# The last product of a two-block network with the roles of its operands exchanged: tokens stationary, 512 columns of the weight moving

## The chip, the cores and the metric

The kernel runs on one NeuronCore of a Trainium2 chip. The metric is the device time of one execution in microseconds (us). Every number below comes from the runs of the kernel before, or from one profiled execution of it.

## The reference, cut to what matters

The network is a first block of two layers and a second block that ends in a feed-forward part and a norm over the features. There are 256 tokens and 16 more in front of them (272 columns), 1024 features and 2816 hidden features. The change touches only the last lines: the product with `w_down` (2816 by 1024, in the kernel `w_ffn_out_2`), the sum with `h`, and the final `rmsnorm`. The output has the 256 tokens as rows.

```python
D_MODEL = 1024; D_FF = 2816; N_META = 16; EPS = 1e-6

def rmsnorm(x, w):
    xf = x.astype(jnp.float32)
    y = xf * lax.rsqrt(jnp.mean(xf * xf, axis=-1, keepdims=True) + EPS)
    return (y * w.astype(jnp.float32)).astype(x.dtype)

def conv_ffn(h, norm_w, w_in, conv_w, conv_b, w_down):
    u = rmsnorm(h, norm_w)
    hid = causal_dwconv(u @ w_in.astype(u.dtype), conv_w, conv_b)
    up, gate = jnp.split(hid, 2, axis=-1)
    return (jax.nn.silu(gate) * up) @ w_down.astype(h.dtype)

def second_block(...):
    ...
        h = h + valid_h * conv_ffn(h, norm_ffn_w[i], w_ffn_in[i], ffn_conv_w[i], ffn_conv_b[i], w_ffn_out[i])
    y = rmsnorm(h, norm_final_w)
    return y[:, BLOCK:]
```

## The kernel before

Everything in the kernel is held with the features on the 128 partitions and the tokens along the free axis: the state `H` is 128 x 8 x 272, the last hidden layer `FH`, `FL` is 128 x 22 x 256 (the 16 first tokens are left out there). Precision is kept by splitting: each operand is written as a high part rounded to float32r (`wh` of a weight, `FH` of the hidden layer) and a low part (`wl`, `FL`), and a product is the sum of three: high x high, high x low weight, low x high weight. In `gemm` the 128 x 128 block of the weight is the stationary operand (the first that `e.matmul` takes after the output), and the tokens, 256 to 274 columns, move. L969 is the product with `wh`, L971 the one with `wl`; with `FH`, L969 and L971 alternate, and with `FL` there is L969 alone.

The weights come from memory in units of up to 8 blocks of 128 rows by 256 columns (1 MB). SyncE issues one transfer for each unit into one of six buffers `raw` (L2684), as soon as the unit six earlier has been used. ScalarE rounds it to `wh` in four pieces of 512 columns (`high`, L1447), once the unit four earlier has been used; VectorE subtracts to get `wl` (`low`, L2132). Both do this three units ahead of TensorE (`LA = 3`), and the planner `Plan` fixes by counts where each piece stands in an engine's program. TensorE works through the units with waits on the semaphores of the pieces (`s_lo`), and signals the end of a unit (`s_unit`) or of an output bank (`s_acc`). Banks of PSUM are given out from a ring of pairs.

The last product is the group `fd`. Before, it has four groups of 256 output features; each takes three units (8, 8 and 6 blocks of rows). After each group VectorE adds two banks to `H` (`add_h`, L2434), and the steps of the final norm follow, woven into the next group's matmuls by the planner: ScalarE squares each block of `H` into `SQF` (L1432) and writes `FN`, the block scaled by the norm's weight (L1436); GpSimd adds the squares (L2535); TensorE transposes `FN` to tokens on partitions (L932, two transposes of 128 x 128 for each of 8 blocks, each pair after a wait on `s_fn`). After the last matmul the steps that are left run one after another: TensorE sums the squares over partitions by six products of one column with `mean1` (L1056 to L1059), ScalarE takes the root as exp(-0.5 ln(mean + eps)) (L1706, L1708), both engines scale the transposed banks into `OT` (L1713 on ScalarE, L2470 on VectorE, two quarters of the features each), and SyncE issues four transfers of `OT` to the output (L2688), each 256 tokens x 256 features, in the order VectorE, ScalarE, VectorE, ScalarE.

## Time and profile before

| what | value |
|---|---|
| median of 3 runs | 1648.15 us (1646.78 to 1651.79) |
| the profiled execution, its own time | 1651.67 us |
| its span in the profile | 1649.9 us |
| mean granted clock of TensorE in it | 0.993 of full speed |
| TensorE busy | 1609.8 us, 98% of the span |
| VectorE, ScalarE, GpSimd busy | 1119.6, 931.8, 164.5 us |

The profiled execution is one run of its own; 1.8 us of its time lie outside the span, and it is 3.5 us above the median of the runs. A busy share says how much of the span an engine had something in work, which does not tell whether the work was waited for.

### The profile page before, as it was taken

Reading aid. Unit: us, or ns where it says so; the run is one execution under the profiler, and the core shown is the slowest. Engines: PE = TensorE matmul, PEld = TensorE weight load, DVE = VectorE, ACT = ScalarE, POOL = GpSimd, SP = SyncE. Lnnn points to the kernel's source line nnn. Section 1 sums busy time; section 2 is a strip of 40 time slices with the busy share of each in tenths; the row PEclk is TensorE's granted clock in tenths of the full one; section 3 lists DMA queues with packets and bytes.
Section 4 is the critical chain, followed back from the end, with each engine's and each line's share of the span. In section 5 each row is a group of like instructions: output and inputs, shape, how many; then the busy total and the mean of one; then the engine's idle time right before and its main releaser. Section 6 shows DMA issues by size and latency. Waiting matters only on the chain.

```text
span 1649.9 us, 31659 instructions
## 1 busy us (share of the span) xinstructions
PE 1609.8 (98%) x12862; PEld 1562.9 (95%) x12862; DVE 1119.6 (68%) x2419; ACT 931.8 (56%) x2030; POOL 164.5 (10%) x161
## 2 busy tenths in 40 slices
PE   9999999999999999999999999999999989999998
PEld 9999999999999999999989999987898889999997
DVE  7555578786656877575378765676367876788862
ACT  5444365565435764465466543556675876566652
POOL 4000000000000000001100000102332643100000
PEclk9999999999999999999999999999999999999999
DMA  9555555555555555554265655733353335555551
GB/s 292 164 176 167 182 163 179 154 179 172 160 179 176 170 171 161 176 179 126 72 200 173 185 176 178 203 119 99 112 178 121 103 100 166 188 169 188 181 169 44
DMA packets 260257, 266.04 MB, mean 161 GB/s; under 512 B 4787, under 2 KB 259073, under 8 KB 260112
## 3 DMA queue, kind: packets, MB, share of 16 engines
q1 hardware_dynamic: 258576, 260.72, 50.1%
q0 software_dynamic: 1536, 3.29, 0.8%
q8 instruction: 102, 1.67, 0.4%
q14 instruction: 43, 0.35, 0.1%
HBM read 262.90 MB, written 1.09 MB: 160 GB/s over the span
## 4 chain that ended last, share of the span: by engine, by line
PE 85%; DVE 7%; ACT 6%; issue 1%; DVEq 0%; ACTq 0%
PE ps L969 53%; PE ps L971 26%; DVE wl L2132 2%; ACT wh L1447 1%; ACT SP L1248 1%; DVE CY L2220 1%; PE ps L733 1%; PE ps L576 0%; ACT EX L1388 0%; ACT EX L1385 0%; ACT EX L1384 0%; PE ps L753 0%; DVE R L1757 0%; DVE XC L1723 0%; DVE swMX L1918 0%
## 5 line engine op out<-in xcount | busy, mean ns | idle before, releaser
L2132 DVE TENSOR_TENSOR wl<-raw,wh 128x512 fp32r<-128x512 f32 (+1 forms) x968 | 640.7, 710 | 318.0 <-ACT wh L1447 312.2
L1447 ACT ACTIVATE wh<-raw 128x512 fp32r<-128x512 f32 (+1 forms) x1004 | 553.8, 612 | 197.7 <-PE ps L969 193.1
L969 PE MATMUL ps<-XH,wh 128*128 128x258 f32 (+3 forms) x2464 | 621.0, 288 | 4.0 <-ACT XH L1073 3.5
L971 PE MATMUL ps<-XH,wl 128*128 128x258 f32 (+3 forms) x2464 | 616.1, 286 | 0.0
L969 PEld LDWEIGHTS ps<-XH,wh 128*128 128x128 f32 x2464 | 468.1, 190 | 9.3 <-issue 6.5
L971 PEld LDWEIGHTS ps<-XH,wl 128*128 128x128 f32 x2464 | 467.4, 190 | 0.2
L969 PE MATMUL ps<-XL,wh 128*128 128x258 f32 (+3 forms) x2464 | 333.4, 287 | 0.1
L969 PEld LDWEIGHTS ps<-XL,wh 128*128 128x128 f32 x2464 | 315.2, 189 | 2.2 <-issue 1.4
L971 PE MATMUL ps<-HH,wl 128*128 128x272 f32 (+1 forms) x704 | 172.9, 283 | 0.0
L969 PE MATMUL ps<-HH,wh 128*128 128x272 f32 (+1 forms) x704 | 172.9, 284 | 0.0
L971 PEld LDWEIGHTS ps<-HH,wl 128*128 128x128 f32 x704 | 132.4, 188 | 0.0
L969 PEld LDWEIGHTS ps<-HH,wh 128*128 128x128 f32 x704 | 132.3, 188 | 0.0
L1497 ACT ACTIVATE HH<-SG 128x272 fp32r<-128x272 f32 (+1 forms) x88 | 35.8, 426 | 135.1 <-DVE SG L2177 96.4
L969 PE MATMUL ps<-HL,wh 128*128 128x272 f32 (+1 forms) x704 | 93.4, 284 | 0.0
L969 PEld LDWEIGHTS ps<-HL,wh 128*128 128x128 f32 x704 | 88.8, 188 | 0.0
L1479 ACT ACTIVATE SG<-SG,PB 128x256 f32<-128x256 f32 (+1 forms) x66 | 30.4, 508 | 56.5 <-DVE SG L2146 56.4
L2558 POOL TENSOR_TENSOR wl<-raw,wh 128x512 fp32r<-128x512 f32 x36 | 52.0, 1449 | 97.9 <-ACT wh L1447 97.9
L2598 POOL DMA_DIRECT2D R<-in_meta_tokens x1 | 0.5, 519 | 540.5 <-ACT KXH L1093 540.5
L2145 DVE COPY PB<-ps 128x1 f32<-128x1 f32 x156 | 23.5, 151 | 44.4 <-PE ps L969 41.7
L969 PE MATMUL ps<-FH,wh 128*128 128x256 f32 x176 | 43.0, 284 | 0.0
L971 PE MATMUL ps<-FH,wl 128*128 128x256 f32 x176 | 42.5, 281 | 0.0
L2198 DVE SCALAR_TENSOR_TENSOR R<-H,ps 128x272 f32<-128x272 f32 (+1 forms) x48 | 18.4, 425 | 31.4 <-PE ps L969 31.4
(448 smaller groups left out, 2113.9 us busy)
## 6 DMA issues: line engine op xcount, KB each, us to landing
raw<-in_ffn_wg SPq DMA_DIRECT2D x44, 1024.0 KB, 5.3
raw<-in_ffn_wu SPq DMA_DIRECT2D x44, 1024.0 KB, 5.4
raw<-in_w_in SPq DMA_DIRECT2D x33, 1024.0 KB, 5.3
raw<-in_ffn_wd SPq DMA_DIRECT2D x32, 1024.0 KB, 5.2
raw<-in_w_ffn_in SPq DMA_DIRECT2D x22, 1024.0 KB, 5.1
raw<-in_ffn_wd SPq DMA_DIRECT2D x16, 768.0 KB, 4.6
raw<-in_conv_w_in SPq DMA_DIRECT2D x12, 1024.0 KB, 5.2
raw<-in_kv_w SPq DMA_DIRECT2D x8, 1024.0 KB, 5.4
```

The source lines that it names most:

```text
L733: mm = e.matmul(PS[7][64 * par:64 * par + 64, n0:T], VN[0:rows_, n, gs], Pt[0:rows_, par, :], start=n == 0, stop=n == 2)
L969: mm = e.matmul(o, hi[:, k, c], xk, start=begin, stop=stop)
L971: e.matmul(o, lo[:, k, c], xk, start=False, stop=False)
L1248: e.activation(P2[0:n, par, c0:c1], P2[0:n, par, c0:c1], ACT.Exp, bias=NM[0:n, par, q:q + 1], accum_out=SM[0:n, par, q:q + 1])
L1447: e.activation(wh[u.n % NH][:, c], raw[u.n % NR][:, c], ACT.Copy).then_inc(s_hi, 1)
L1479: e.activation(sg[:, m, n0:T], sg[:, m, n0:T], ACT.Silu, bias=PB[:, 4 * (j % 2) + m:4 * (j % 2) + m + 1]).then_inc(s_sg, 1)
L1497: e.activation(HH[f][:, 2 * j + m, n0:T], sg[:, m, n0:T], ACT.Copy).then_inc(s_hh, 1)
L2132: e.tensor_tensor(wl[u.n % NR][:, c], raw[u.n % NR][:, c], wh[u.n % NH][:, c].bitcast(F32), ALU.subtract).then_inc(s_lo, 1)
L2145: e.tensor_copy(PB[:, p:p + 1], PS[G.b0 + m][:, n:n + 1])
L2198: e.scalar_tensor_tensor(out=R[:, k, n0:T], in0=H[:, k, n0:T], scalar=ALPHA if i in (1, 4) else 2 * ALPHA, in1=PS[b][:, c0:c0 + T - n0], o ...
L2220: e.scalar_tensor_tensor(out=dst[m][:, o:T], in0=PS[G.b0 + m][:, 0:T - o], scalar=pc("ssd_conv_w_2", 24 * (3 - o) + c + m), in1=dst[m][:, ...
L2558: e.tensor_tensor(wl[u.n % NR][:, c], raw[u.n % NR][:, c], wh[u.n % NH][:, c].bitcast(F32), ALU.subtract).then_inc(s_lop, 1)
```

## The change

The product `fd` is computed the other way round. The stationary operand is now a block of 128 hidden features by 128 tokens of `FH` or `FL`, and the moving one is 512 columns of a row block of the weight; the output is 128 tokens on partitions by 512 features, a full bank of PSUM, so that two halves of the tokens and two halves of the features fill four banks, which gather over the whole product. A weight unit has two row blocks by all 1024 columns (`Rows`, 11 units of 1 MB), in four pieces of 512 columns as before. `H` is brought into the four banks ahead of the product by 16 transposes (L969 of the kernel after), and the products are added on top of it (L984, L985, L986), so that `add_h` goes for this product, and with it `SQF`, `FN`, the sums on GpSimd, the 16 transposes of `FN` and the six products with `mean1`. The norm is done by token: ScalarE squares a bank of 512 features with the sum along the free axis as a second result (`accum_out`), for each half of the tokens twice, then mean and root on 128 x 1; the first half of the features is multiplied by the norm's weight on VectorE and by the root on ScalarE, the second half by both at once on VectorE. The weight of the norm, repeated on all partitions (`WB`, 128 x 1024), is loaded on GpSimd's queue while the product before is under way, and its row leaves the table of parameters that is loaded and transposed at the start (one transfer less, and one transpose of 120 instead of 128 columns). The output goes in four transfers of 128 tokens x 512 features.

```diff
+        self.cut = [slice(q * self.step * ncol, min(g, (q + 1) * self.step) * ncol) for q in range(self.npiece)]
+class Rows(Unit):
+    def __init__(self, n, src, kg, ncol, last):
+        super().__init__(n, src, kg, 2, ncol, kg == 0, last)
+        self.npiece = 4
+        self.split_at = {q: q for q in range(4)}
+        self.cut = [slice(k * ncol + c, k * ncol + c + ncol // 2) for c in (0, ncol // 2) for k in range(2)]
...
+    def pieces(self, u):
+        u.pool = self.pool
+        for q in range(u.npiece):
+            self.n_hi += 1
+            u.hi.append(self.n_hi)
+            if q in self.pool:
+                self.n_lop += 1
+                u.lo.append(("pool", self.n_lop))
+            else:
+                self.n_lo += 1
+                u.lo.append(("dve", self.n_lo))
+    def rows(self, name, src, kg, nk):
+        u = Rows(len(self.units), src[kg * 128:(kg + 2) * 128, :], kg, src.shape[1], kg + 2 == nk)
+        self.pieces(u)
+        self.n_unit += 1
+        u.done = ("unit", self.n_unit)
+        self.units.append(u)
+        self.groups[name] = Group(name, [u], 0, 6, self.n_acc, [], False)
...
-            OT, FN, SQF = sb(st2, "OT", [128, 2, D]), sb(st2, "FN", [128, 4, NO]), sb(st2, "SQF", [128, 3, NO])
+            OT, WB, SQJ, FS = (sb(st2, n, w) for n, w in (("OT", [128, 2, D]), ("WB", [128, D]), ("SQJ", [128, 512]),
+                                                         ("FS", [128, 8])))
...
-    P.ring, P.rate = (0, 2), 8
-    for j in range(4):
-        G = P.group(("fd", j), A["w_ffn_out_2"][0], KF, 256 * j, 2, two(s_h2, 8 + 2 * j), queue=4)
-    P.drain("last")
-    stat_bank, stat_free = 2 - G.b0, P.bank[2 - G.b0]
+    assert not P.pending
+    fd_pair = P.ring[(P.pair + 1) % 3]
+    fd_bank, fd_free = (6, 7, fd_pair, fd_pair + 1), (P.bank[fd_pair], P.bank[fd_pair + 1])
+    for j in range(KF // 2):
+        P.rows(("fd", j), A["w_ffn_out_2"][0], 2 * j, KF)
+    fd_acc = P.n_acc
...
-        for k in range(KD):
-            yield
-            b, i = 4 + k // 2, k % 4
-            e.wait_ge(s_fn, k + 1)
+    def pe_last(e):
+        e.wait_ge(s_rs, 8)
+        e.wait_ge(s_yb, 16)
+        e.wait_ge(s_h2, 8)
+        for t in range(2):
+            for half in range(2):
+                if t:
+                    e.wait_ge(*fd_free[half])
+                for k in range(4):
+                    n0 = NMETA + 128 * t
+                    e.matmul(PS[fd_bank[2 * t + half]][:, 128 * k:128 * k + 128], H[:, 4 * half + k, n0:n0 + 128],
+                             ident[:], is_transpose=True, start=k == 0, stop=False)
+        for j in range(KF // 2):
+            u = groups["fd", j].units[0]
+            hi, lo = wh[u.n % NH], wl[u.n % NR]
             for t in range(2):
-                c0 = 256 * t + 128 * (k % 2)
-                tr = e.transpose(PS[b][:, c0:c0 + 128], FN[:, i, 128 * t:128 * t + 128], ident[:])
-            tr.then_inc(s_lt, 1)
-            yield
+                for half in range(2):
+                    o = PS[fd_bank[2 * t + half]][:]
+                    for k in range(2):
+                        kk, q = u.kg + k, 2 * half + k
+                        if t == 0:
+                            e.wait_ge(s_lo, u.lo[q][1])
+                        if t == 0 and half == 0:
+                            e.wait_ge(s_hl, 88 + kk + 1)
+                        xh, xl = (x[:, kk, 128 * t:128 * t + 128] for x in (FH, FL))
+                        e.matmul(o, xh, hi[:, u.cut[q]], start=False, stop=False)
+                        e.matmul(o, xh, lo[:, u.cut[q]], start=False, stop=False)
+                        mm = e.matmul(o, xl, hi[:, u.cut[q]], start=False, stop=u.last and k == 1)
+                    if u.last:
+                        mm.then_inc(s_acc, 1)
+            if not u.last:
+                mm.then_inc(s_unit, 1)
...
-        gemms([("fd", j) for j in range(4)], x_fd)
-        side.run(at["last"])
-        e.wait_ge(*stat_free)
-        for t in range(2):
-            q, o = slice(128 * t, 128 * t + 128), PS[stat_bank][:, t:t + 1]
-            e.wait_ge(s_lacc, 5)
-            e.matmul(o, SQF[:, 0, q], mean1[:, 0:1], start=True, stop=False)
-            e.wait_ge(s_lsq, 8)
-            e.matmul(o, SQF[:, 1, q], mean1[:, 0:1], start=False, stop=False)
-            mm = e.matmul(o, SQF[:, 2, q], mean1[:, 0:1], start=False, stop=True)
-        mm.then_inc(s_ms, 1)
+        pe_last(e)
...
-            i = 1 + k % 2 if k else 0
-            e.wait_ge(s_h2, 8 + k + 1)
-            if k > 2:
-                e.wait_ge(s_lacc, k - 2)
-            e.activation(SQF[:, i, :], H[:, k, NMETA:T], ACT.Square).then_inc(s_lsq, 1)
-            yield
-            if k > 3:
-                e.wait_ge(s_lt, k - 3)
-            e.activation(FN[:, k % 4, :], H[:, k, NMETA:T], ACT.Copy, scale=pc("norm_final_w_2", k)).then_inc(s_fn, 1)
...
-        for j in range(4):
+        for j in range(KF // 2):
             group(("fd", j))
-            side.run(groups["fd", j].after)
-        side.run(at["last"])
-        e.wait_ge(s_ms, 1)
-        e.activation(LNV[:, 0:2], PS[stat_bank][:, 0:2], ACT.Ln, bias=cc[:, 1:2]).then_inc(s_lnv, 1)
-        e.wait_ge(s_lnv, 9)
-        e.activation(RS[:, 0:2], LNV[:, 0:2], ACT.Exp, scale=-0.5).then_inc(s_rs, 1)
-        e.wait_ge(s_rs, 9)
-        for b in (1, 3):
-            e.wait_ge(s_lt, 2 * b + 2)
-            for t in range(2):
-                e.activation(OT[:, t, 256 * b:256 * b + 256], PS[4 + b][:, 256 * t:256 * t + 256], ACT.Copy,
-                             scale=RS[:, t:t + 1]).then_inc(s_oa, 1)
+        for t in range(2):
+            for half in range(2):
+                n = 2 * t + half
+                e.wait_ge(s_acc, fd_acc + n + 1)
+                e.activation(SQJ[:], PS[fd_bank[n]][:], ACT.Square, accum_out=FS[:, n:n + 1]).then_inc(s_fsq, 1)
+                if half == 0:
+                    e.wait_ge(s_fsq, n + 1)
+                    e.activation(FS[:, 4 + t:5 + t], FS[:, n:n + 1], ACT.Identity, scale=1.0 / D,
+                                 bias=cc[:, 1:2]).then_inc(s_fse, 1)
+            e.wait_ge(s_fsq, 2 * t + 2)
+            e.wait_ge(s_fse, t + 1)
+            e.activation(LNV[:, t:t + 1], FS[:, 2 * t + 1:2 * t + 2], ACT.Ln, scale=1.0 / D,
+                         bias=FS[:, 4 + t:5 + t]).then_inc(s_lnv, 1)
+            e.wait_ge(s_lnv, 9 + t)
+            e.activation(RS[:, t:t + 1], LNV[:, t:t + 1], ACT.Exp, scale=-0.5).then_inc(s_rs, 1)
+            e.wait_ge(s_rs, 9 + t)
+            e.wait_ge(s_wm, t + 1)
+            e.activation(OT[:, t, 0:512], OT[:, t, 0:512], ACT.Copy, scale=RS[:, t:t + 1]).then_inc(s_oa, 1)
...
-        for j in range(4):
-            add_h(group(("fd", j)), j, NMETA)
-        side.run(at["last"])
-        e.wait_ge(s_rs, 9)
-        for b in (0, 2):
-            e.wait_ge(s_lt, 2 * b + 2)
-            for t in range(2):
-                e.tensor_scalar(OT[:, t, 256 * b:256 * b + 256], PS[4 + b][:, 256 * t:256 * t + 256], RS[:, t:t + 1],
-                                None, ALU.mult).then_inc(s_od, 1)
+        for j in range(KF // 2):
+            group(("fd", j))
+        e.wait_ge(s_wb, 16)
+        for t in range(2):
+            e.wait_ge(s_fsq, 2 * t + 1)
+            e.tensor_tensor(OT[:, t, 0:512], PS[fd_bank[2 * t]][:], WB[:, 0:512], ALU.mult).then_inc(s_wm, 1)
+            e.wait_ge(s_rs, 9 + t)
+            e.scalar_tensor_tensor(out=OT[:, t, 512:D], in0=PS[fd_bank[2 * t + 1]][:], scalar=RS[:, t:t + 1],
+                                   in1=WB[:, 512:D], op0=ALU.mult, op1=ALU.mult).then_inc(s_od, 1)
...
-                e.tensor_tensor(SQF[:, 0, :], SQF[:, 0, :], SQF[:, i, :], ALU.add).then_inc(s_lacc, 1)
...
+            if j == 2:
+                e.wait_ge(s_acc, groups["fu", 1].acc + 2)
+                nw = A["norm_final_w_2"]
+                e.dma_start(WB[:], bass.AP(tensor=nw.tensor, offset=nw.offset, ap=[[0, 128], [1, D]])).then_inc(s_wb, 16)
...
-        for b in range(4):
-            e.wait_ge(s_oa if b % 2 else s_od, 2 * (b // 2) + 2)
-            e.dma_start(out[0].rearrange("(t p) c -> p t c", p=128)[:, :, 256 * b:256 * b + 256],
-                        OT[:, :, 256 * b:256 * b + 256]).then_inc(s_out, 16)
+        for t in range(2):
+            for half, s in enumerate((s_oa, s_od)):
+                c = slice(512 * half, 512 * half + 512)
+                e.wait_ge(s, t + 1)
```

On TensorE, the place where the product `fd` begins. The names give the output, then the moving and the stationary operand; a wait stands in brackets. Before, the 258-column matmuls of the product ahead are followed at once by the first of 528 matmuls of 256 columns:

```order
L971 MATMUL ps<-XH,wl 128x258
L969 MATMUL ps<-XL,wh 128x258 x16
L969 MATMUL ps<-FH,wh 128x256 [waits w_lo,hh,ft]
L971 MATMUL ps<-FH,wl 128x256
L969 MATMUL ps<-FH,wh 128x256
L971 MATMUL ps<-FH,wl 128x256
```

In the kernel after, at the same place:

```order
L1027 MATMUL ps<-XH,wl 128x258
L1025 MATMUL ps<-XL,wh 128x258 x16
L969 MATMUL ps<-ident,H 128x128 [waits h2,yb,rs]
L969 MATMUL ps<-ident,H 128x128 x7
L969 MATMUL ps<-ident,H 128x128 [waits ft]
L969 MATMUL ps<-ident,H 128x128 x3
L969 MATMUL ps<-ident,H 128x128 [waits ft]
L969 MATMUL ps<-ident,H 128x128 x3
L984 MATMUL ps<-wh,FH 128x512 [waits hl,w_lo]
L985 MATMUL ps<-wl,FH 128x512
L986 MATMUL ps<-wh,FL 128x512
L984 MATMUL ps<-wh,FH 128x512 [waits hl,w_lo]
```

Sixteen transposes of `H` stand now ahead of the product, in three pieces with waits on `h2`, `yb`, `rs` and `ft`, and then matmuls of 512 columns with `FH` or `FL` stationary, 264 in all.

On ScalarE, from the last pieces of the weights to the end of the program. Before:

```order
L1447 ACTIVATE wh<-raw 128x512 [waits unit,raw3]
L1447 ACTIVATE wh<-raw 128x512 x2
L1432 ACTIVATE SQF<-H 128x256 [waits lacc,h2]
L1436 ACTIVATE FN<-H,PV 128x256 [waits lt]
L1432 ACTIVATE SQF<-H 128x256 [waits lacc,h2]
L1436 ACTIVATE FN<-H,PV 128x256 [waits lt]
L1432 ACTIVATE SQF<-H 128x256 [waits lacc,h2]
L1436 ACTIVATE FN<-H,PV 128x256 [waits lt]
L1432 ACTIVATE SQF<-H 128x256 [waits lacc,h2]
L1436 ACTIVATE FN<-H,PV 128x256 [waits lt]
L1706 ACTIVATE LNV<-ps,cc 128x2 [waits ms]
L1708 ACTIVATE RS<-LNV 128x2 [waits lnv]
```

After:

```order
L1482 ACTIVATE wh<-raw 128x512 x3
L1742 ACTIVATE SQJ,FS<-ps 128x512 [waits acc]
L1745 ACTIVATE FS<-FS,cc 128x1 [waits fsq]
L1742 ACTIVATE SQJ,FS<-ps 128x512 [waits acc]
L1749 ACTIVATE LNV<-FS 128x1 [waits fse,fsq]
L1752 ACTIVATE RS<-LNV 128x1 [waits lnv]
L1755 ACTIVATE OT<-OT,RS 128x512 [waits wm,rs]
L1742 ACTIVATE SQJ,FS<-ps 128x512 [waits acc]
L1745 ACTIVATE FS<-FS,cc 128x1 [waits fsq]
L1742 ACTIVATE SQJ,FS<-ps 128x512 [waits acc]
L1749 ACTIVATE LNV<-FS 128x1 [waits fse,fsq]
L1752 ACTIVATE RS<-LNV 128x1 [waits lnv]
```

The squares and `FN` of the last four blocks of `H` and the scaling of four bank halves have gone; in their place stand two equal chains of six, one for each half of the tokens, the first of them ahead of the second in the queue.

## Rows read from the trace of the kernel before

**Rows 1.** The page's first parts: busy time of the engines, granted clock by slice
```profile
PE 1609.8 (98%) x12862; PEld 1562.9 (95%) x12862; DVE 1119.6 (68%) x2419; ACT 931.8 (56%) x2030; POOL 164.5 (10%) x161
...
PEclk9999999999999999999999999999999999999999
```

**Rows 2.** Windows: us, busy and count of PE, PEld, DVE, ACT, POOL, PEclk, DMA
```profile
1574.45:1640.12 65.67, 64.49 (x542) 63.96 (x540) 28.85 (x50) 26.36 (x52) 3.98 (x5) 1.00 0.32 101
1640.12:1649.88 9.76, 2.22 (x17) 1.79 (x16) 2.41 (x6) 3.57 (x10) 0.00 (x0) 0.74 0.31 107
```

**Rows 3.** Costliest groups between 1574 and 1640 us, by form
```profile
L2132 DVE TENSOR_TENSOR wl<-raw,wh 128x512 fp32r<-128x512 f32 x36 | 23.7, 705 | 17.7 <-ACT wh L1447 17.1
L969 PE MATMUL ps<-FL,wh 128*128 128x256 f32 x176 | 22.8, 281 | 0.0
...
L1447 ACT ACTIVATE wh<-raw 128x512 fp32r<-128x512 f32 x36 | 20.3, 620 | 20.4 <-PE ps L969 20.4
...
L932 PE MATMUL ps<-ident,FN 128*128 128x128 f32 x12 | 2.4, 285 | 1.2 <-ACT FN L1436 1.2
```

**Rows 4.** Timeline of TensorE in the last product: start, us, instructions
```profile
1578.24 2.06 PE L969 MATMUL ps<-FL,wh 128*128 128x256 f32 x16
...
1583.93 2.06 PE L969 MATMUL ps<-FL,wh 128*128 128x256 f32 x16
```

**Rows 5.** The same of an earlier product with 272 columns
```profile
471.71 2.16 PE L969 MATMUL ps<-HL,wh 128*128 128x272 f32 x16
...
477.71 2.16 PE L969 MATMUL ps<-HL,wh 128*128 128x272 f32 x16
```

**Rows 6.** The same: plain float32 products, transposes, and a 512-column matmul
```profile
772.47 0.59 PE L672 MATMUL ps<-faPT,VM 128*128 128x256 f32 x2
772.90 0.59 PE L673 MATMUL ps<-faPT,VM 128*128 128x256 f32 x2
...
800.49 0.27 PE L626 MATMUL ps<-ident,faP 128*16 128x128 f32 x1
800.60 0.27 PE L627 MATMUL ps<-ident,faP 128*16 128x128 f32 x1
...
828.89 0.49 PE L950 MATMUL ps<-XH,ZR 8*128 8x512 f32 x1
829.31 0.39 PE L969 MATMUL ps<-OH,wh 128*128 128x256 f32 x1
```

**Rows 7.** Chain that ended last, 1639 us to the end: start, us, what
```profile
1640.15 0.43 DVE H L2434
...
1643.89 0.27 ACT LNV L1706
...
1644.19 0.21 ACT RS L1708
```

**Rows 8.** Timeline of all engines from 1644 us on
```profile
1644.43 1.66 DVE L2470 TENSOR_SCALAR OT<-ps,RS 128x256 f32<-128x256 f32 x4 [3.53 <-ACT RS L1708]
1645.33 2.00 SPq L2688 DMA_DIRECT2D out_y<-OT  x4
```

**Rows 9.** ScalarE by form over the whole span
```profile
L1447 ACT ACTIVATE wh<-raw 128x512 fp32r<-128x512 f32 x968 | 540.4, 619 | 193.9 <-PE ps L969 189.3 <-DMA raw<-in_ffn_wg 2.8 <-DMA raw<-in_ffn_wu 1.8
...
L1447 ACT ACTIVATE wh<-raw 128x256 fp32r<-128x256 f32 x36 | 13.4, 409 | 3.8 <-PE ps L969 3.8
...
L1713 ACT ACTIVATE OT<-ps,RS 128x256 f32<-128x256 f32 x4 | 1.6, 477 | 0.0
```

**Rows 10.** Timeline of ScalarE: an activation that accumulates, and the next
```profile
1177.09 0.51 ACT L1248 ACTIVATE SP<-SP,swNM 128x272 f32<-128x272 f32 x1
1177.50 0.19 ACT L1248 ACTIVATION_READ_ACCUMULATOR SP<-SP,swNM 128x1 f32 x1
1177.60 0.40 ACT L1248 ACTIVATE SP<-SP,swNM 128x144 f32<-128x144 f32 x1
```

**Rows 11.** The page's last part: weight transfers, us from issue to landing
```profile
raw<-in_w_ffn_in SPq DMA_DIRECT2D x22, 1024.0 KB, 5.1
```

## What the change does to the time: the prediction

> **What bounds the kernel now.** The reader should look first at the shares of the page: TensorE is busy 98% of the span, and its granted clock is at the full level (2.4 GHz) in every slice [rows 1]. So a change is worth what it takes from TensorE's own stream, or from the stretch at the end in which TensorE has nothing to do. Two windows part these [rows 2]. The last product runs from 1574.45 to 1640.12 us, 65.67 us, with TensorE busy for 64.49 of them; the tail from there to the span's end takes 9.76 us, with TensorE busy for 2.22.
>
> Inside the product, one unit of 48 matmuls of 256 columns takes 1583.93 - 1578.24 = 5.69 us [rows 4], 0.1186 us each. At 2.4 GHz, 256 columns are 0.1067 us, so 0.012 us of each matmul are something else. There are 3 x 176 = 528 such matmuls [rows 3], 62.6 us. The other 65.67 - 62.6 = 3.1 us are the twelve transposes of FN that stand within the product, and the 1.2 us for which TensorE waits on ScalarE for them [rows 3].
>
> The tail is a chain with no spare engine: VectorE adds at 1640.15, ScalarE has the logarithm at 1643.89 and the root at 1644.19, and the scaling ends at 1644.43 + 1.66 = 1646.09 [rows 7, 8]. The four output transfers are issued from 1645.33 on in 2.00 us, so one takes 0.5 us of SyncE's queue, the last is issued at 1646.83, and the span ends 3.05 us later.
>
> **The product itself.** 264 matmuls of 512 columns take the place of 528 of 256. The columns streamed are the same; what can change is the 0.012 us each. How it goes with the width decides the first term. The 272-column product has a unit in 477.71 - 471.71 = 6.00 us, 0.1250 each [rows 5], against 0.1133 of pure columns: again 0.012 more. So I take it as a cost of each matmul: 512 columns are 0.2133 + 0.012 = 0.225 us, the product 264 x 0.225 = 59.4 us, 3.2 us less. The bounds: from below, plain float32 products of 256 columns, two passes each and so 512 column steps, follow one another in 0.43 us for two, 0.215 each [rows 6]; that is 56.8 us, 5.8 less. From above, if the extra is in proportion to the columns (0.1186 x 2 = 0.237), 62.6 us, nothing gained. I choose 0.225 since two widths give the same constant, though they lie close together: the step from 256 to 272 is 0.0064 where a pure column rate gives 0.0067 and a proportional one 0.0074.
>
> The Trainium skill, page "TensorE: Matmul & The Clock Gate", section "Back-to-back issue gap", gives the warm gap as N / 2.4 + 2.5 ns. By it the estimate is 0.2158 us for 512 columns, 57.0 us for the product and 2.4 us below my sum. For 256 columns it gives 0.1092 where the row has 0.1186, so here the stream carries 0.009 us that this rule leaves out, and I don't take it as the likeliest.
>
> **What goes from and comes to TensorE beside it.** The 3.1 us of transposes and waits go. Sixteen transposes of H come in front. Transposes in a row are 0.11 us apart [rows 6], 1.8 us, and 0.1 for each change of kind (the first matmul behind one takes 0.39 where the mean is 0.28 [rows 3, 6]), 2.0 in all; at most the 2.4 / 12 = 0.2 each that those of FN are busy [rows 3], 3.2. Their waits are met long before: the banks belong to a group three back in the ring, read out during the two groups of 5.7 us that follow it. The product stretch is then 59.4 + 2.0 = 61.4 us, against 65.67: **4.25 us less**.
>
> **The engines that split the weights.** A unit now takes 24 x 0.225 = 5.4 us. VectorE needs four pieces of 0.705 = 2.8 us, ScalarE four of 0.620 = 2.5 us [rows 3], three units ahead; both lose the squares, FN and the adds. A transfer lands after 5.1 us [rows 11] and has about two units before ScalarE wants it. The new transfers have rows of 4 KB instead of 1 KB, which I cost at nothing; the cover ends only if a landing takes over 10.8 us. All four pieces of a unit are wanted in its first half (t = 0), not spread over it; they are ready a unit or more before. So nothing. The new load of WB is 0.5 MB, half of a unit's transfer, some 100 us ahead of its use; the same room of two units covers what it delays. One small transfer less at the start lies beside the first weights. Nothing for both.
>
> **The tail.** Each bank ends six matmuls, 1.35 us, after the one ahead. Call the end of the last E. ScalarE does the squares of 512 elements with a sum. From memory 512 take 0.619 and 256 take 0.409, and reading PSUM instead adds 0.07 (0.477 for 256) [rows 9]. Accumulating 272 elements keeps the engine for 1177.60 - 1177.09 = 0.51 us, with the sum written by 1177.69, 0.60 after the start [rows 10]; 240 more columns are 0.20, PSUM 0.07: 0.9 us until the result. Mean-and-eps on one column 0.25 (as the logarithm, 0.27, and the exponential, 0.21 [rows 7]), OT 0.62. The queue runs in order, and the second half's chain stands behind the first's: squares of bank 1 from E - 4.05 to -3.15, mean to -2.9; bank 2 from -2.7 to -1.8; logarithm and root to -1.3; OT to -0.7; bank 3 to +0.2, mean to +0.45; bank 4 to +1.35; logarithm and root to +1.85. So the last squares start 0.45 us late because of the chain ahead of them. Then OT on ScalarE ends at +2.5 and VectorE's last operation (512 wide from PSUM, 0.705 + 0.05) at +2.6. SyncE issues the third transfer at +2.5 and the last at +3.0; with the 3.05 us of before the end is at E + 6.05, against 9.73 (1649.88 - 1640.15): **3.7 us less**. Bounds: 4.6 less if the squares take 0.7 and the last landing is quicker with half the bytes in flight; 3.2 less if each new operation costs 0.1 more.
>
> **Sum.** 4.25 + 3.7 = 7.95 us. The profiled execution took 1651.67 us, so 1643.7 for one like it; the median of the runs is 3.5 us below that, and from it the change gives 1648.15 - 7.95 = **1640.2 us**.
>
> **Rivals.**
> (b) The extra is hidden behind a long matmul and 512 columns cost 0.215: 10.6 saved, 1637.6 us. For it: the plain products' 0.215. Against: their weights change less often, and 272 columns hide no more than 256 do.
> (c) The extra goes with the columns, 0.237: 3.2 us of gain go, 1643.4 us. For it: only the closeness of the two widths. It falls just at the bound of 0.3% (4.9 us), which is about what a measurement of this kernel can tell from no change.
> (d) On the other side: a float32r matmul of 512 columns streams at half the rate. The one such row has 0.42 us from its start to the next (L950) [rows 6], which is 512 columns at 1.2 GHz. 264 x (0.42 - 0.225) = 51.5 us more, 1691.7 us. It decides as soon as a matmul takes over 0.225 + 7.95 / 264 = 0.255 us. Against it: that row's own duration is 0.49; half rate would need 0.43 and the 0.17 that a 256-column row has beyond its columns (0.28 - 0.107), 0.60. 0.213 + 0.17 and a load of 0.11 that stood in the open are 0.49, as recorded; it has 8 rows of contraction where its neighbours have 128, and the gap is then that of a change of kind.
> (e) The tail moves but doesn't shrink: the chain on ScalarE or the landing of the output takes up the gain. 4.25 us remain, 1643.9. For it: two chains in one queue. Against: seven dependent steps between matmul end and output become four.
> (f) The pieces come late: at 0.7 us of wait in each of 11 units the gain is gone, 1648 us, and slower beyond. The room of two units speaks against it.
> (g) Matmuls of 512 columns overlap each other in part, below one column a cycle. If 512 took no longer than the 0.1186 that 256 take now, the product would be 31.3 us, 28.1 less than my sum, 1612.1 us. The rows have 0.463 ns per column at 256 and 0.42 for the plain ones, none below 1 / 2.4 GHz, so hardly a chance. The same section of the Trainium skill names about 131 ns as the sustained spacing at N = 512 (34.6 us for the product, an estimate by that page); no row here comes near it.
>
> **How the numbers follow.** Chances: my sum (spacing of 0.220 to 0.230 and a tail gain over 3 us) 0.51, (b) 0.19, (c) 0.14, (d) 0.03, (e) 0.07, (f) 0.03, (g) 0.01, anything else 0.02. Predicted is the first, 1640.2 us. The range is from the low bound of the product with a good tail, 1636.8, to (c) and (e) with half a microsecond of the runs' own spread, 1644.5; outside are (d), (f), (g) and the rest, with the edges of the other cases. Faster by over 0.3% (below 1643.2 us): my sum, (b), (g), a third of (c) and (e): 0.78. Within 0.3%: the rest of (c) and (e), half of (f): 0.16. Slower: (d), half of (f), the rest: 0.06.
>
> **What would show it.** In the profile after: units of 24 matmuls 5.4 us apart (5.2 in (b), 5.7 in (c), over 6.1 in (d)); sixteen transposes within 2 us and no wait of TensorE for ScalarE in the product; the product over in 61.4 us; squares of about 0.7 us with the sum's row behind, the last pair starting some 0.4 us after the last matmul; the last transfer issued 3 us after it and the end 6 us after it. A wait of TensorE on `wl` or of ScalarE on `raw` in the product would prove (f); a spacing outside 0.215 to 0.237, or a table load between the squares and the logarithm, would make the prediction wrong.

## The result, and the profile of the kernel after

The kernel after takes 1641.33 us (median of 5 runs, 1640.87 to 1642.96), the kernel before 1649.68 us (median of 5, 1646.78 to 1651.79). The ratio is 0.9954 with a 95% interval of 0.9943 to 0.9964: 7.6 us less, 5.9 to 9.4 (the two medians lie 8.35 apart). Forecast were 1640.2 us and 7.95 us less, from a base of 1648.15; with the base of 1649.68 that the five runs give, the same 7.95 make 1641.7. The profiled execution of the kernel after took 1641.67 us, with a span of 1639.8.

The page has TensorE busy 98% of the span as before [rows 1]. A 9 in the row of the granted clock says 0.9 or more; that it is full in the last product is shown by the 1.00 of the window below:

```profile
PE 1603.6 (98%) x12586; PEld 1545.0 (94%) x12586; DVE 1116.8 (68%) x2411; ACT 927.9 (57%) x2024; POOL 161.3 (10%) x156
...
PEclk9999999999999999999999999999999999999999
```

The two stretches of [rows 2], now parted at the end of the last matmul's columns (1634.35 + 0.23 = 1634.58); the columns are us, then busy time and count of PE, PEld, DVE, ACT, POOL, then PEclk, DMA share and GB/s:

```profile
1571.49:1634.58 63.09, 63.09 (x282) 51.29 (x280) 26.79 (x46) 25.35 (x50) 0.00 (x0) 1.00 0.29 101
1634.58:1639.80 5.22, 0.16 (x1) 0.00 (x0) 1.44 (x2) 2.09 (x6) 0.00 (x0) 0.78 0.52 201
```

From the first transpose of H to there it is 63.09 us, against 65.67: 2.6 less, where 4.25 were forecast. The tail is 5.22 us against 9.76: 4.5 less, where 3.7 were forecast. Together 7.1 of the 7.95. The profile before had its last product start at 1574.45, this one at 1571.49; those 2.96 us lie ahead of the last product, where the change adds the load of `WB` and takes out one small transfer (see the repeated profile below).

The timeline of TensorE where the new product begins, and its last matmul:

```profile
1571.49 1.91 PE L969 MATMUL ps<-ident,H 128*128 128x128 f32 x16
1573.15 0.48 PE L984 MATMUL ps<-wh,FH 128*128 128x512 f32 x1
1573.47 0.39 PE L985 MATMUL ps<-wl,FH 128*128 128x512 f32 x1
...
1634.35 0.40 PE L986 MATMUL ps<-wh,FL 128*128 128x512 f32 x1
```

The 16 transposes take 1573.15 - 1571.49 = 1.66 us, and the first matmul behind them 0.09 more than the rest. From the second matmul (1573.47) to the last (1634.35) are 262 steps of 0.2324 us. That is the number of the forecast that was off: 0.225 there. Nothing waits; the groups of the product and of the engines that split the weights [rows 3]:

```profile
L984 PE MATMUL ps<-wh,FH 128*128 128x512 f32 x88 | 34.8, 396 | 0.0
L986 PE MATMUL ps<-wh,FL 128*128 128x512 f32 x88 | 34.7, 395 | 0.0
...
L2173 DVE TENSOR_TENSOR wl<-raw,wh 128x512 fp32r<-128x512 f32 x36 | 22.4, 686 | 19.7 <-ACT wh L1482 19.7
L1482 ACT ACTIVATE wh<-raw 128x512 fp32r<-128x512 f32 x36 | 19.6, 619 | 19.3 <-PE ps L986 19.3
```

ScalarE's idle time of 19.3 us is spent waiting for TensorE, as the 20.4 before, and no row has TensorE waiting for anyone. The end of the kernel on ScalarE (start, us, what), where [rows 7, 8] had the chain of before:

```profile
1634.61 0.29 ACT L1745 ACTIVATE FS<-FS,cc 128x1 f32<-128x1 f32 x1
1634.81 0.58 ACT L1742 ACTIVATE SQJ<-ps 128x512 f32<-128x512 f32 x1
1635.29 0.19 ACT L1742 ACTIVATION_READ_ACCUMULATOR SQJ<-ps 128x1 f32 x1
1635.51 0.29 ACT L1749 ACTIVATE LNV<-FS 128x1 f32<-128x1 f32 x1
1635.84 0.20 ACT L1752 ACTIVATE RS<-LNV 128x1 f32<-128x1 f32 x1
1636.07 0.72 ACT L1755 ACTIVATE OT<-OT,RS 128x512 f32<-128x512 f32 x1
```

and on VectorE and SyncE:

```profile
1636.07 0.75 DVE L2511 SCALAR_TENSOR_TENSOR OT<-ps,RS,WB 128x512 f32<-128x512 f32 x1 [0.77 <-ACT RS L1752]
1636.82 0.81 SPq L2725 DMA_DIRECT2D out_y<-OT  x2
```

The squares of the last bank start at 1634.81, 0.23 us after the end of its columns. The row of their sum ends at 1635.29 + 0.19 = 1635.48, and the logarithm starts at 1635.51, 0.70 us after the squares did. The last output operation ends at 1636.82, the last transfer is issued at about 1637.2, and the span ends 2.6 us later.

### The profile page after: what moved, and what is told of

Same layout as the page of the kernel before. It is cut to its first block, busy times and chain, and to the rows that moved or that the text cites. A ratio compares the mean times of both kernels' runs of the same rounds, so it can differ in the third digit from the quotient of the medians.

```text
span 1639.8 us, 31087 instructions
## 1 busy us (share of the span) xinstructions
PE 1603.6 (98%) x12586; PEld 1545.0 (94%) x12586; DVE 1116.8 (68%) x2411; ACT 927.9 (57%) x2024; POOL 161.3 (10%) x156
## 4 chain that ended last, share of the span: by engine, by line
PE 85%; DVE 7%; ACT 6%; issue 1%; ACTq 0%; DVEq 0%
PE ps L1025 51%; PE ps L1027 25%; DVE wl L2173 2%; PE ps L985 1%; PE ps L986 1%; PE ps L984 1%; ACT wh L1482 1%; ACT SP L1294 1%; DVE CY L2261 1%; PE ps L764 1%; ACT EX L1434 1%; ACT EX L1431 0%; PE ps L607 0%; ACT EX L1430 0%; PE ps L784 0%
## 5 line engine op out<-in xcount | busy, mean ns | idle before, releaser
L2222 DVE TENSOR_TENSOR HL<-SG,HH 128x272 fp32r<-128x272 f32 (+1 forms) x88 | 36.3, 433 | 4.5 <-ACT HH L1532 0.9
L984 PE MATMUL ps<-wh,FH 128*128 128x512 f32 x88 | 34.8, 396 | 0.0
```

Source lines behind the costliest of these rows:

```text
L984: e.matmul(o, xh, hi[:, u.cut[q]], start=False, stop=False)
L2222: e.tensor_tensor(HL[f][:, 2 * j + m, n0:T], sg[:, m, n0:T], HH[f][:, 2 * j + m, n0:T].bitcast(F32), ALU.subtract).then_inc(s_hl, 1)
```

## The experiments

Every profile below is read in the same two stretches. E is the last matmul's start and the 0.23 us of its columns.

**The kernel before once more.** No edit.

> The kernel before once more, unchanged, for a second profile of it. The profile that the forecast was read from took 1651.67 us, and up to the start of the last product it was 2.96 us longer than the profile after, in a part that the change does not touch. If that was the clock of that execution (its granted clock fell between 1240 and 1360 us where the other's did not), a second profile of the same program has the last product starting at another time, near 1571.5 to 1574.5 us, and the product and the tail again at 65.7 and 9.8 us. If the unchanged part were really slower in the program before, it starts at 1574.5 again.

```profile
1639.24 0.75 DVE L2434 TENSOR_TENSOR H<-H,ps 128x256 f32<-128x256 f32 x2 [15.39 <-PE ps L969]
...
1643.51 1.66 DVE L2470 TENSOR_SCALAR OT<-ps,RS 128x256 f32<-128x256 f32 x4 [3.52 <-ACT RS L1708]
1644.42 2.00 SPq L2688 DMA_DIRECT2D out_y<-OT  x4
```

The last product starts at 1573.55 and not 1574.45; from there to the first row above are 65.7 us, and from it to the end of the span (1649.0) 9.76. The two stretches are the same to 0.03 us, and the part ahead of them moves with the clock. In windows of 10 us the granted clock is below full in all three profiles between 1070 and 1120 us; beyond that, it is so in the profile before from 1240 to 1260, 1330 to 1340 and 1350 to 1360 (0.83 to 0.94), in this one at 1120 to 1130 and from 1330 to 1360, in the profile after from 1340 to 1360 alone. Added up over all windows, what is missing to the full clock is 8.5 us in both profiles of the kernel before and in that of the next experiment, which has the kernel after's program up to here: their last products start at 1574.45, 1573.55 and 1573.86. It is 5.1 us in the profile after and in those of the third transfer on ScalarE's queue and of the three together: 1571.49, 1570.78 and 1570.60. So at the same clock both programs come to the last product at the same time within about 1 us, and no cost or gain of the change is seen there. Whether the clock falls less often with the change, these profiles do not tell, and some of the difference between the 7.1 us of the stretches and what the runs give may be that.

**Columns cut in two.**

```diff
-                        e.matmul(o, xh, hi[:, u.cut[q]], start=False, stop=False)
-                        e.matmul(o, xh, lo[:, u.cut[q]], start=False, stop=False)
-                        mm = e.matmul(o, xl, hi[:, u.cut[q]], start=False, stop=u.last and k == 1)
+                        c0 = u.cut[q].start
+                        for x, w, end in ((xh, hi, False), (xh, lo, False), (xl, hi, u.last and k == 1)):
+                            for c in (0, 256):
+                                mm = e.matmul(o[:, c:c + 256], x, w[:, c0 + c:c0 + c + 256], start=False,
+                                              stop=end and c > 0)
```

> The kernel after, with each matmul of 512 columns cut in two of 256: the same layout, the same units and tail, 528 matmuls. This is the width alone. Theory A (fixed cost): each at 0.1186 us, the product at 62.6 us against 61.4, time 1.2 us up, 1642.5; with a special cost of weights as moving operand of 0.0075 per 512 columns it is 0.1224 each and 64.6 us, 3.2 us up. Theory B (by column): 0.1186 each, 1.2 us up. If the width were worth what I forecast, 3.2 us, the time would be 1644.5.

1644.22 us (median of 6 runs), a ratio to the kernel before of 0.9966, 0.9954 to 0.9979. By the medians alone this is 2.9 us over the kernel after, and nearer to the 1644.5 of the last sentence than to 1642.5. But its runs spread from 1642.05 to 1645.97 with the clock, and runs with the same mean granted clock lie closer to those of the kernel after: 1642.05 against 1641.01 to 1641.67 at 0.996, and 1643.40 against 1642.96 at 0.995 (at 0.997, one run of each, 1643.02 against 1640.87). The product itself decides. The profile, with two matmuls in a row of the timeline, begins

```profile
1573.86 1.91 PE L969 MATMUL ps<-ident,H 128*128 128x128 f32 x16
...
1575.84 0.40 PE L987 MATMUL ps<-wl,FH 128*128 128x256 f32 x2
```

and its last pair starts at

```profile
1638.02 0.40 PE L987 MATMUL ps<-wh,FL 128*128 128x256 f32 x2
```

(1638.02 - 1575.84) / 524 = 0.1187 us for 256 columns, the product 62.7 us against 61.4: the width alone is worth 1.3 us, not 3.2. The spacing of 256 columns is that of the old layout [rows 4], so at this width which operand is the weight does not matter.

**Spacing by width, by type and by bank.** Ahead of the transposes stand eight loops such as

```diff
+        for i in range(32):
+            e.matmul(PS[6][:, 0:320], FH[:, i % 8, 0:128], ff[:, 0:320], start=True, stop=True)
```

> The kernel after, with stretches of matmuls ahead of the transposes of H that only measure; their results are overwritten. Each has 32 in a row with FH as both operands and the stationary block changed every time: float32r with 256, 320, 384, 448 and 512 columns into one bank, 512 columns into two banks in turn, bfloat16 with 512 columns, and 16 of plain float32 with 512. Theory A (a cost of 0.012 us for each matmul, and something else in the new product that made its 512 columns 0.2325 instead of 0.225): 0.119, 0.145, 0.172, 0.199, 0.225 us apart. Theory B (most of the extra goes with the columns, on the line through 0.1186 at 256 and 0.2325 at 512): 0.119, 0.147, 0.176, 0.204, 0.2325. Theory C (the same bank written many times in a row costs 0.0075 each): the stretch with two banks is at 0.225 and the one with a single bank at 0.2325; A and B see no difference between them. If the extra is one of float32r, bfloat16 with 512 columns stands at 0.215 to 0.22; if it is one of the array or the load, at 0.2325 too.

The profile, one row for each loop. The spacing is the difference between two starts by 32; the stretch behind the last one began at 1626.95.

```profile
1571.06 3.99 PE L967 MATMUL ps<-FH 128*128 128x256 f32 x32
1574.89 4.86 PE L969 MATMUL ps<-FH 128*128 128x320 f32 x32
1579.58 5.71 PE L971 MATMUL ps<-FH 128*128 128x384 f32 x32
1585.13 6.77 PE L973 MATMUL ps<-FH 128*128 128x448 f32 x32
1591.74 7.46 PE L975 MATMUL ps<-FH 128*128 128x512 f32 x32
1599.04 7.41 PE L977 MATMUL ps<-FH 128*128 128x512 f32 x32
1606.30 7.08 PE L980 MATMUL ps<-FH 128*128 128x512 bf16 x32
1613.22 13.90 PE L983 MATMUL ps<-FH 128*128 128x512 f32 x32
```

256 to 512 columns: 0.120, 0.147, 0.173, 0.207, 0.228; two banks in turn 0.227; bfloat16 0.216; plain float32 0.429 for each of its 32 records, two for one matmul. The forecast's fixed cost (theory A) fits four of the five widths (0.0130, 0.0132, 0.0134 and 0.0148 above the pure columns; 448 has 0.0199), and theory C is out. But no stretch has the product's 0.2324: something in the product was not in the stretch.

**Where the operands lie.** The same with one thing changed at a time.

> The kernel after, with eight measuring stretches ahead of the transposes of H, to find what parts the 0.2281 us of a float32r matmul of 512 columns in the first probe from the 0.2325 in the product. Each has 32 or 33 matmuls of 512 columns with one thing changed: (1) as in the first probe, FH stationary in 8 blocks and the same 512 columns of FH moving, each matmul its own sum; (2) one sum over all 32; (3) the moving columns changed each time; (4) the stationary block the same each time; (5) another tile (XH) moving; (6) XH stationary and FH moving; (7) the product's pattern FH, FH, FL stationary with XH moving, one sum; (8) as 5 with 256 columns. Theory A (one fixed cost of each float32r matmul, whatever it reads): all of 1 to 7 within 0.2281 and 0.229, 8 at 0.119. Theory D (where the moving columns or the stationary block lie matters): those of 5, 6 or 7 at 0.2325. Theory E (adding into a bank costs more than writing it): 2 and 7 at 0.2325. If reloading a changed block is the cost, 4 is lower than the rest, near 0.216.

```profile
1570.16 7.45 PE L967 MATMUL ps<-FH 128*128 128x512 f32 x32
...
1591.95 7.42 PE L973 MATMUL ps<-FH 128*128 128x512 f32 x32
1599.21 7.62 PE L975 MATMUL ps<-XH,FH 128*128 128x512 f32 x32
1606.67 7.60 PE L977 MATMUL ps<-FH,XH 128*128 128x512 f32 x32
```

Stretches 1 to 4 (the second and third start at 1577.45 and 1584.70) are 0.228, 0.227, 0.227 and 0.227: adding into a bank, other moving columns, or a stationary block that stays the same change nothing. Stretch 5, FH stationary and XH moving, has (1606.67 - 1599.21) / 32 = 0.233, stretch 6, the other way round, 0.232, and stretch 7 (33 matmuls from 1614.10 to 1621.80) 0.233. No other engine was at work from 1584.70 on, so the 0.006 us between stretches 3 and 4 and stretches 5 to 7 are not what another engine's work costs. Theory D holds: 512 columns cost 0.006 us more when the operands lie in different tiles, as they do in the product.

> The kernel after, with eight measuring stretches of 32 float32r matmuls each, to follow what the second probe showed: 512 columns are 0.2268 us apart with both operands in FH and 0.233 with one in FH and one in XH. (1 to 4) FH stationary and XH moving with 256, 320, 384 and 448 columns; (5) both in FH, 256 columns, with no other engine at work; (6) both in FH but 16 KB apart, 512 columns; (7) FH stationary, XL moving, 512; (8) both in XH, 512. If in different tiles the extra goes with the columns, 1 to 4 lie on the line from 0.1188 at 256 to 0.2331 at 512: 0.147, 0.176, 0.2045; if it is a step above some width, they follow 0.119 + 0.417 ns a column (0.1455, 0.172, 0.199) up to the step. If being in one tile is what matters, 6 and 8 are at 0.227 and 7 at 0.233; if it is the distance between the operands, 6 is at 0.233 like the rest. 5 separates the two laws at 256: 0.1135 if the same-tile stream is cheaper by its columns there too, 0.119 if a fixed part rules.

```profile
1573.25 4.00 PE L967 MATMUL ps<-XH,FH 128*128 128x256 f32 x32
1577.09 4.87 PE L969 MATMUL ps<-XH,FH 128*128 128x320 f32 x32
1581.79 5.79 PE L971 MATMUL ps<-XH,FH 128*128 128x384 f32 x32
1587.42 6.68 PE L973 MATMUL ps<-XH,FH 128*128 128x448 f32 x32
1593.94 3.99 PE L975 MATMUL ps<-FH 128*128 128x256 f32 x32
1597.76 7.44 PE L977 MATMUL ps<-FH 128*128 128x512 f32 x32
1605.05 7.63 PE L979 MATMUL ps<-XL,FH 128*128 128x512 f32 x32
1612.51 7.54 PE L981 MATMUL ps<-XH 128*128 128x512 f32 x32
```

The last stretch ended at 1619.88. In different tiles 256 to 448 columns are 0.120, 0.147, 0.176 and 0.204, and 512 (the seventh row, XL moving) 0.233: each 64 columns add 0.027 to 0.029 us, where 64 columns at 2.4 GHz are 0.0267. So the extra grows with the columns, from 0.013 at 256 to 0.020 at 512, theory B, on the line drawn ahead of the run. Within FH, 256 are 0.119 (fifth) and 512 are 0.228 even 16 KB apart (sixth): there the extra is 0.013 to 0.0145 at both. Both in XH (eighth) is 0.230, between the two. What of the place makes the difference, the tile or an address, these runs do not settle. Nor does the difference hold at every width: 448 columns within FH had 0.207 in the first probe, and here, in different tiles, 0.204.

**Banks in turn.** All four pieces of a unit are waited for, then the two halves of the features alternate:

```diff
-                for half in range(2):
-                    o = PS[fd_bank[2 * t + half]][:]
-                    for k in range(2):
...
+                    for x, w, end in ((xh, hi, False), (xh, lo, False), (xl, hi, u.last and k == 1)):
+                        for half in range(2):
+                            mm = e.matmul(PS[fd_bank[2 * t + half]][:], x, w[:, u.cut[2 * half + k]], start=False,
+                                          stop=end)
```

> The kernel after, with the matmuls of a unit in an order by which two banks are written in turn, instead of six times in a row each. Theory C (the same bank in a row costs): spacing 0.225 instead of 0.2325, the product 2 us shorter. Theories A and B: 0.2325 as before, the product the same within 0.2 us. The last two banks end together then, so that the tail starts for both at once and may be up to 1 us longer.

From the second pair (1572.84) to the last (1633.26) the spacing is 0.2324, unchanged (one profile; its granted clock stands at 0.95 from 10 to 340 us, where its 272-column matmuls are 0.125 us apart as in the other profiles, and at 1.00 in the product): theory C is out in the product too. TensorE's last pair and ScalarE's rows behind it:

```profile
1633.26 0.62 PE L983 MATMUL ps<-wh,FL 128*128 128x512 f32 x2
```

```profile
1633.72 0.57 ACT L1740 ACTIVATE SQJ<-ps 128x512 f32<-128x512 f32 x1
...
1634.61 0.58 ACT L1740 ACTIVATE SQJ<-ps 128x512 f32<-128x512 f32 x1
...
```

E is 1633.72, and the squares of the last bank start 0.89 us behind it instead of 0.23, since those of its neighbour, whose bank ends one matmul earlier, are ahead of them. The tail is 1639.6 - 1633.72 = 5.9 us. So the order of the change, in which one bank ends 1.4 us ahead of the next, is worth 0.7 us of the tail in this one profile.

**Without H.** The 16 transposes are left out and the first matmul of each bank starts its sum; the output lacks the term h.

> The kernel after without the 16 transposes of H; the sum with H is left out of the output. It measures what bringing H into the banks costs TensorE. If the transposes cost what their row shows, 1.66 us and 0.1 for the first matmul behind them, the stretch from the product ahead to the last matmul is 1.75 us shorter, 61.4 instead of 63.1 us, and the rest stays.

```profile
1570.24 2.07 PE L1019 MATMUL ps<-XL,wh 128*128 128x258 f32 x16
1572.14 0.40 PE L978 MATMUL ps<-wh,FH 128*128 128x512 f32 x1
```

The product starts right behind the 258-column matmuls, and E is 1633.49: 61.35 us against 63.09, 1.74 us as expected.

**The first chain out of the way.** The last four steps of the product are (unit 9, first tokens), (10, first), (9, second), (10, second):

```diff
+        done = [(j, t) for j in range(KF // 2 - 2) for t in range(2)]
+        done += [(9, 0), (10, 0), (9, 1), (10, 1)]
+        for j, t in done:
```

> The kernel after, with the last two units taken for the first 128 tokens first and then for the second, so that the chain of the first half starts 2.8 us earlier and is out of ScalarE's way. My forecast had the last squares 0.45 us late because of the chain ahead of them; in the profile after they started at 1634.81, 0.2 us after the last matmul. Theory A (the queue on ScalarE holds them): they start within 0.05 us of the last bank's signal, and the span ends 0.2 us earlier after the last matmul, 5.0 instead of 5.2. Theory F (the output transfers of the first half, issued late, hold those of the second): the gain is larger, 0.5 us or more. If neither holds, the tail stays 5.2.

```profile
1635.93 0.40 PE L987 MATMUL ps<-wh,FL 128*128 128x512 f32 x1
```

```profile
1634.96 0.60 ACT L1743 ACTIVATE SQJ<-ps 128x512 f32<-128x512 f32 x1 [2.17 <-PE ps L987]
...
1636.36 0.60 ACT L1743 ACTIVATE SQJ<-ps 128x512 f32<-128x512 f32 x1 [0.38 <-PE ps L987]
...
```

E is 1636.16 and the last squares start 0.20 us behind it, where ScalarE had been idle for 0.38 us, against 0.23 in the kernel after; the tail is 1641.4 - 1636.16 = 5.2 us. Neither theory has its gain: in the kernel after the chain ahead held the squares up by 0.03 us at most. The 0.20 us passes between the last column and the start of an engine that waits for it.

**The third transfer on ScalarE's queue.**

```diff
-        for t in range(2):
-            for half, s in enumerate((s_oa, s_od)):
+        for t, half, s, n in ((0, 0, s_oa, 1), (0, 1, s_od, 1), (1, 1, s_od, 2)):
...
+        e.wait_ge(s_oa, 2)
+        e.dma_start(out[0, 128:256, 0:512], OT[:, 1, 0:512]).then_inc(s_out, 16)
```

> The kernel after, with the third output transfer (second tokens, first half of the features) issued by ScalarE's own queue behind its last operation; SyncE issues the other three. If SyncE's serial issues of 0.4 to 0.5 us bound the end, the last transfer is issued right after VectorE's last operation and the tail shrinks by 0.4 us, from 5.2 to 4.8 us after the last matmul. If the landing of the last bytes bounds it, it stays at 5.2.

```profile
1633.32 3.16 SPq L2726 DMA_DIRECT2D out_y<-OT  x3
...
1635.37 0.75 DVE L2513 SCALAR_TENSOR_TENSOR OT<-ps,RS,WB 128x512 f32<-128x512 f32 x1 [0.78 <-ACT RS L1752]
1636.12 0.39 ACTq L1757 DMA_DIRECT2D out_y<-OT  x1
```

SyncE's last issue ends at 1633.32 + 3.16 = 1636.48, with VectorE's last operation ended at 1636.12, so both are issued at once, 0.4 us earlier than in a row. The span still ends at 1639.2, 3.08 us after that operation, against 2.98 in the kernel after; with E at 1633.86 the tail is 5.3 us, where 4.8 or 5.2 were expected. The two land together and later: their median from issue to landing is 2.5 us for ScalarE's and 2.3 for SyncE's, against 2.2 in the kernel after.

**The three together**, with the mean-and-eps on VectorE:

```diff
-                    e.activation(FS[:, 4 + t:5 + t], FS[:, n:n + 1], ACT.Identity, scale=1.0 / D,
-                                 bias=cc[:, 1:2]).then_inc(s_fse, 1)
...
+            e.tensor_scalar(FS[:, 4 + t:5 + t], FS[:, 2 * t:2 * t + 1], 1.0 / D, 1e-6, ALU.mult,
+                            ALU.add).then_inc(s_fse, 1)
```

> The kernel after with three changes of its tail together: the last two units taken for the first tokens first, the mean-and-eps of 128 x 1 done on VectorE instead of ScalarE (with the second square's discarded result written into OT), and the third output transfer issued by ScalarE. From the profile after: 0.2 us for the late start of the last squares and 0.4 us for one issue of SyncE, so the tail is 4.6 us instead of 5.2, and the time 0.6 us below that of the kernel after, 1640.7 us: a difference that lies within what a measurement of this kernel can tell. Against the kernel before it is 8.2 to 9 us faster, a ratio of about 0.995.

```profile
1633.46 0.40 PE L987 MATMUL ps<-wh,FL 128*128 128x512 f32 x1
```

1641.41 us (median of 6), a ratio of 0.9956, 0.9943 to 0.9969: no better than the change alone (0.9954). E is 1633.69 and the span ends at 1639.0, a tail of 5.3 us and not the 4.6 expected: the last squares start 0.20 us after E, and the landing takes the saved issue back as above. The two timed versions do not beat the kernel after, and the others, single profiles, give no reason to expect it.

## Why the prediction held, and where it did not

**What bounds the kernel.** Held. TensorE has no wait in the product, the clock is full there, and the gain is the product and the tail. The sentence that the clock is full in every slice read too much out of the 9s: windows of 10 us ahead of the product go down to 0.83 in that profile and to 0.81 in its repetition, and they move the start of the product by some 3 us from one execution to the next.

**The product, the term 264 x 0.225.** This step failed. I took the 0.012 us above the pure columns as a cost of each matmul, because 256 and 272 columns had the same. In the kernel 512 columns take 0.2324, so 264 of them are 61.4 us and the width gives 1.3 us and not 3.2, as the halved columns show directly. The extra grows with the columns when the operands lie in different tiles. By its own condition, a spacing of 0.220 to 0.230, the case that I gave 0.51 did not come; 0.2324 lies between it and rival (c), 0.237, which had 0.14. The two widths were 16 columns apart, and the difference between the laws there, 0.0007 us, was less than what the same width shows in two places (5.69 us for a unit of 48 matmuls in [rows 4], 0.1185 each, and 0.119 to 0.120 in the probes). By the Trainium skill's N / 2.4 + 2.5 ns ("TensorE: Matmul & The Clock Gate", "Back-to-back issue gap") it would be 0.2158: that is what the bfloat16 stretch has (0.2163), not the float32r of the product.

**The lower bound of 0.215.** Misread. The two records of plain float32 in [rows 6] are not two matmuls but the two halves of one, 0.43 us for 256 columns; the first probe has 0.429 for a record of 512 columns, 0.858 us for a matmul. The Trainium skill, page "FP8 and Floating Point Precision", section "TensorE Precision Notes", says that true FP32 takes four passes through the array; four times 512 columns at 2.4 GHz are 0.853, and the trace agrees. By that a record of 256 columns is still 512 column steps in 0.215, but these are steps of another type, in passes of 256 columns. What rival (b) rested on was the belief that a float32r matmul of 512 columns would come to the same, and none did: the lowest is 0.227.

**Rival (d), half rate.** Out: in no stretch are float32r matmuls of 512 columns more than 0.233 us apart, and the first one behind the transposes has 0.32. That the 0.42 us behind the row of [rows 6] are a change of kind, as I argued, no run tried.

**Rivals (e), (f) and (g).** Out: the tail shrank by 4.5 us, no engine waited for a piece, and no stretch of 512 columns was under 0.216.

**Transposes and waits.** 3.1 us off and 2.0 on were forecast; 1.74 on is measured by leaving the transposes out, and no wait. Held, with 0.25 us too much on the cost side.

**The splitting engines.** Held: no wait of TensorE for a piece, no wait of ScalarE for a transfer. The transfers of `w_ffn_out`, now with the long rows, land in 4.9 us in the median, where those of 1 MB took 5.4 before:

```profile
raw<-in_w_ffn_out SPq DMA_DIRECT2D x11, 1024.0 KB, 4.9
```

**The tail.** Held in its shape, 0.8 us undersized. Three terms were off. A square with its sum takes 0.70 and not 0.90 (the squares from PSUM alone 0.58 to 0.60, no more than the 0.62 of the rounding from memory, where I had added 0.07). The last squares start 0.23 us after E and not 0.45, since those ahead of them were as short, and the row between starts at 1634.61. And from the last issue to the end it is 2.6 us and not 3.05. The forecast's better bound, 4.6 us less, named the first and the last of these, and that is about what came. Two transfers are issued there instead of four; whether that is why the last lands sooner was not tried. Of the 4.5 us, 3.7 are the chain up to the last output operation (1646.09 - 1640.12 = 5.97 us before, 1636.82 - 1634.58 = 2.24 after) and 0.8 what follows it (3.8 before, 2.98 after). What ends the kernel now is the landing: in four versions of the tail (the change, the first chain out of the way, the third transfer on ScalarE's queue, the three together) the span ends 2.98 to 3.08 us after the last output operation, whoever issues. The Trainium skill, page "DMA: Bandwidth & Descriptors", section "Issuing engines are not separate DMA queues", says that issuing from several engines saves only the sequencer's time of the issue; here not even that showed, 0.4 us of issue saved and none of it in the span.

**The sum.** 7.95 us forecast, 7.1 in the two stretches of the profile, 7.6 by the runs. Two errors, 1.95 us too much for the width and 0.8 too little for the tail, took back part of each other, and that is luck; the total is closer than its terms. That 1641.33 us lies only 1.1 above the 1640.2 says less still, as the base of the forecast was 1.5 us lower than that of the result. Most of the gain comes from the tail, which the forecast had as the smaller part.

## What to carry to other kernels

A spacing read at two widths that lie close together cannot be drawn out to twice the width: keep both laws and price them, or look for a row far away. Turning the last product so that its output has the rows of the result removes the transposes and sums behind it, and a tail without overlap is worth reading step by step even where it is half a per cent of the span: here it gave 4.5 of 7.1 us. Let the banks of a last product end one after another, not together.

## What the runs showed of the hardware

A float32r matmul of 512 columns is 0.227 to 0.228 us from the next with both operands in one tile (FH), 0.230 in another (XH), and 0.232 to 0.233 with the operands in different tiles, in either role; 256 columns take 0.119 to 0.120 in all. Bfloat16 at 512 columns takes 0.216. Whether the stationary block changes, whether the sum goes on in the bank and whether banks alternate made no difference over 0.0013 us. At 448 columns the order was the other way (0.207 within FH, 0.204 in different tiles). ScalarE, idle and waiting for a bank, starts 0.20 us after the last columns. Plain float32 takes 0.858 us for 512 columns and shows two records for each matmul.
